# Output weights loaded, split and interleaved over other slots in the last head's period, and a final norm without GpSimd

## What was changed

In the last period the first eight pieces of the output weights are loaded in slots 19, 21, 23, 25, 27, 28, 29 and 30 instead of 19 to 26. They are split in slots 23, 25 to 28 and 30 to 32 instead of 30 to 37, and all later ones one slot earlier than before. Within a slot the splits come behind the steps of the head chains instead of ahead of them. The first split of `mixed` moves from slot 30 to 29. The loads of the residual, the gate row and the last gain (1 MB each), all in slot 34, go to slots 39, 45 and 51. In the last norm the product with the gain leaves GpSimd: VectorE makes it for column chunks 0 and 1 before the row's scale is known, and applies scale and gain in one operation to chunks 2 and 3; ScalarE applies the scale to chunks 0 and 1.

```diff
--- before.py
+++ after.py
@@ -370,6 +370,19 @@
                   [(k, hf) for k in range(FIRST.stop, LAST.start) for hf in range(2)] + \
                   [(k, hf) for hf in range(2) for k in LAST]
 
+        WO_FIRST_LOADS = (19, 21, 23, 25, 27, 28, 29, 30)
+        WO_FIRST_SPLITS = (23, 25, 26, 27, 28, 30, 31, 32)
+
+        def wo_loads(slot):
+            if slot >= 33:
+                return (slot - 25,) if slot - 25 < 2 * KT else ()
+            return (WO_FIRST_LOADS.index(slot),) if slot in WO_FIRST_LOADS else ()
+
+        def wo_splits(slot):
+            if slot >= 37:
+                return (slot - 29,) if slot - 29 < 2 * KT else ()
+            return (WO_FIRST_SPLITS.index(slot),) if slot in WO_FIRST_SPLITS else ()
+
         def wo_lo_place(q):
 
             by_pool = (q + 2) // 3
@@ -516,19 +529,19 @@
                     for k in own_ahead(slot, 2):
                         load_own(KT * m + k)
                     if m == H - 1:
-                        if 19 <= slot < 27:
-                            load_wo(slot - 19)
-                        if slot == 34:
+                        for q in wo_loads(slot):
+                            load_wo(q)
+                        if slot == 39:
                             sp.wait_ge(own_used, KT * H)
                             sp.dma_start(y[:, :], x_own).then_inc(x_again, 16)
+                        if slot == 45:
                             sp.wait_ge(gate_stored, 16 * CHUNKS)
                             sp.dma_start(gate_all[:, :], gate_dram.to_broadcast([P, D])).then_inc(gate_in, 16)
+                        if slot == 51:
                             sp.dma_start(fg_all[:, :], final_g.to_broadcast([P, D])).then_inc(final_g_in, 16)
-                        if slot >= 33 and slot - 33 + 8 < 2 * KT:
-                            load_wo(slot - 33 + 8)
                     chain_loads(m, slot)
-            for ch in range(CHUNKS):
-                sp.wait_ge((y_done_dve, y_done_act)[ch % 2], ch // 2 + 1)
+            for ch in (0, 2, 1, 3):
+                sp.wait_ge((y_done_act, y_done_dve)[ch // 2], ch % 2 + 1)
                 sp.dma_start(out[:, ch * HALF:(ch + 1) * HALF], half(y_scaled, ch)).then_inc(y_stored, 16)
             sp.wait_ge(y_stored, 16 * CHUNKS)
 
@@ -601,20 +614,15 @@
 
                         pool.wait_ge(base_done, SOLVE_OPS * m + 6)
                         pool.memset(g_u[:, :], 0.0).then_inc(u_zero, 1)
-                    if m == H - 1 and 0 <= slot - 30 < 2 * KT and wo_lo_place(slot - 30)[0] is wo_lo_pool:
-                        split_wo(slot - 30)
+                    if m == H - 1:
+                        for q in wo_splits(slot):
+                            if wo_lo_place(q)[0] is wo_lo_pool:
+                                split_wo(q)
                     if slot == 31:
 
                         pool.wait_ge(fox_bias_in, 16 * m + 16)
                         b = blk(rows_bc[:, :], NB - 1)
                         pool.tensor_tensor(b, b, causal_fox[:, :], ALU.add).then_inc(fox_masked, 1)
-
-
-            pool.wait_ge(final_g_in, 16)
-            for ch in range(CHUNKS):
-                pool.wait_ge(y_added, 2 * ch + 2)
-                pool.tensor_tensor(half(y_scaled, ch), half(y[:, :], ch), half(fg_all[:, :], ch), ALU.mult)\
-                    .then_inc(y_gained, 1)
 
 
         @block.tensor
@@ -1112,8 +1120,6 @@
                     first = slot in (KT, 2 * KT)
                     if first:
                         fox(m, slot)
-                    if m == H - 1 and 0 <= slot - 30 < 2 * KT:
-                        split_wo(slot - 30)
                     for s in delta_steps(m, slot):
                         delta(m, s)
                     for s in early_steps(m, slot):
@@ -1121,7 +1127,9 @@
                     if not first:
                         fox(m, slot)
                     if m == H - 1:
-                        if slot == 30:
+                        for q in wo_splits(slot):
+                            split_wo(q)
+                        if slot == 29:
                             act.wait_ge(own_used, KT * m + 12)
                             act.wait_ge(fox_done, m)
                             act.wait_ge(gdn_done, m)
@@ -1142,7 +1150,7 @@
             act.wait_ge(y_norm, 1)
             act.activation(yrstd, yln, ACT.Exp, scale=-0.5).then_inc(y_norm, 1)
             act.wait_ge(y_norm, 2)
-            for ch in range(1, CHUNKS, 2):
+            for ch in range(2):
                 act.wait_ge(y_gained, ch + 1)
                 act.activation(half(y_scaled, ch), half(y_scaled, ch), ACT.Copy, scale=yrstd).then_inc(y_done_act, 1)
 
@@ -1517,8 +1525,6 @@
                 conv_tap_of(0, 0, i)
             for m in range(H):
                 for slot in range(SLOTS):
-                    if m == H - 1 and 0 <= slot - 30 < 2 * KT and wo_lo_place(slot - 30)[0] is wo_lo_dve:
-                        split_wo(slot - 30)
                     if 1 <= slot < TAPS:
                         conv_tap_of(m, 1, slot)
                     if 48 < slot < 48 + TAPS and m < H - 1:
@@ -1539,15 +1545,19 @@
                     if m < CHUNKS and slot == GATE_ROW + 1:
                         gate_bias(m)
                     if m == H - 1:
-                        if slot == 30:
+                        if slot == 29:
                             split_mixed(1, 0, H - 1)
                             split_mixed(2, H, 2 * H - 1)
                         if slot == 48:
                             split_mixed(3, H - 1, H)
                         if slot == 57:
                             split_mixed(4, 2 * H - 1, 2 * H)
+                        for q in wo_splits(slot):
+                            if wo_lo_place(q)[0] is wo_lo_dve:
+                                split_wo(q)
             dve.wait_ge(gate_in, 16)
             dve.wait_ge(x_again, 16)
+            dve.wait_ge(final_g_in, 16)
             for ch in range(CHUNKS):
                 dve.wait_ge(y_ready, ch + 1)
                 dve.tensor_tensor(half(gated[:, :], ch), ps[:, ch, :], half(gate_all[:, :], ch), ALU.mult)\
@@ -1555,12 +1565,15 @@
                 dve.wait_ge(y_added, 2 * ch + 1)
                 yc = half(y[:, :], ch)
                 dve.tensor_tensor(yc, yc, half(gated[:, :], ch), ALU.add).then_inc(y_added, 1)
+                if ch < 2:
+                    dve.wait_ge(y_added, 2 * ch + 2)
+                    dve.tensor_tensor(half(y_scaled, ch), yc, half(fg_all[:, :], ch), ALU.mult).then_inc(y_gained, 1)
             dve.wait_ge(y_sq, CHUNKS)
             dve.tensor_reduce(yss, ysq, AXIS.X, ALU.add).then_inc(y_sum, 1)
             dve.wait_ge(y_norm, 2)
-            for ch in range(0, CHUNKS, 2):
-                dve.wait_ge(y_gained, ch + 1)
-                dve.tensor_scalar(half(y_scaled, ch), half(y_scaled, ch), yrstd, None, ALU.mult).then_inc(y_done_dve, 1)
+            for ch in range(2, CHUNKS):
+                dve.scalar_tensor_tensor(out=half(y_scaled, ch), in0=half(y[:, :], ch), scalar=yrstd,
+                                         in1=half(fg_all[:, :], ch), op0=ALU.mult, op1=ALU.mult).then_inc(y_done_dve, 1)
 
 
 def build_program(nc, shapes):
```

## The computation

```python
mod = silu(c) @ w_ada + b_ada
shift, scale, gate = jnp.split(mod, 3, axis=-1)
h = rmsnorm(x, norm_g) * (1.0 + scale) + shift
fq, fk, fv, fz, ff, gq, gk, gv, gz, ga, gb = split_cols(h @ w_in)
fox_o = forgetting_attention(fq, fk, fv, ff, b_fgate, fox_qn_g, fox_kn_g) * silu(fz)
gdn_o = gated_deltanet(gq, gk, gv, ga, gb, conv_w, A_log, dt_bias, norm_g) * silu(gz)
mixed = concatenate([fox_o, gdn_o])
x = x + gate * (mixed @ w_out)
out = x * rsqrt(mean(x * x) + EPS) * final_g
```

## The kernel as it stood

| | us |
|---|---|
| time, median of 3 runs | 1283.66 (1280.74 to 1305.72) |
| the profiled execution's own time | 1286.86 |
| its span on the slowest core (core 5) | 1285.1 |
| spans of the other cores | 1281.7, 1269.5, 1278.2, 1267.7, 1267.4, 1276.8, 1266.2 |
| TensorE matmul busy, whole span | 1158.4 (90%) |
| VectorE busy | 789.0 (61%) |
| ScalarE busy | 504.9 (39%) |
| GpSimd busy | 418.2 (33%) |
| loading, mean over the span | 123 GB/s |

### Profiler output for the unedited kernel

One profiled execution on the slowest core, in us unless ns is written; L12 is line 12 of the kernel. 1 busy time (PEld: TensorE's weight loads), 2 busy tenths in 40 slices (PEclk: granted clock), 3 DMA queues, 4 the chain that ended last, 5 costly groups with the idle time before them and its releaser, 6 DMA issues.

```text
span 1285.1 us, 16285 instructions; the slowest of 8 cores (1266.2 to 1285.1 us)
## 1 busy us (share of the span) xinstructions
PE 1158.4 (90%) x5952; PEld 964.2 (75%) x5952; DVE 789.0 (61%) x1968; ACT 504.9 (39%) x887; POOL 418.2 (33%) x320
## 2 busy tenths in 40 slices
PE   5376786699999999999999999999999999998796
PEld 3354565687888788888888888888888888887574
DVE  3898976945855585558545852385238623861567
ACT  6676562132424242325232423242324232421645
POOL 1212132421354134412451244124412441242334
PEclk9798897789999999999999999999999999997889
DMA  8989712232144215421443132114211321145464
GB/s 279 319 271 310 262 49 85 91 107 82 48 150 141 90 42 155 140 91 42 144 143 99 42 123 83 49 42 124 82 48 43 123 83 48 43 122 174 150 228 153
DMA packets 61041, 157.48 MB, mean 123 GB/s; under 512 B 7305, under 2 KB 7305, under 8 KB 55457
## 3 DMA queue, kind: packets, MB, share of 16 engines
q1 hardware_dynamic: 60962, 156.44, 37.9%
HBM read 155.30 MB, written 1.12 MB: 122 GB/s over the span
## 4 chain that ended last, share of the span: by engine, by line
PE 72%; DVE 15%; ACT 5%; DMA 5%; issue 2%; POOL 1%; SPq 0%; ACTq 0%; DVEq 0%; POOLq 0%
PE ps L653 47%; PE ps L700 5%; DVE ada L1186 4%; DMA own_raw<-in_w_own 2%; PE ps L697 2%; PE ps L754 2%; PE ps L740 2%; DMA ada<-in_w_mod 2%; PE ps L826 1%; PE ps L750 1%; DVE small L1382 1%; DVE wo_lo L1508 1%; PE ps L814 1%; PE ps L627 1%; PE ps L848 1%
## 5 line engine op out<-in xcount | busy, mean ns | idle before, releaser
L653 PE MATMUL ps<-h_hi,wr_hi 128*128 128x512 f32 x1008 | 342.0, 421 | 36.1 <-DVE h_lo L1199 30.6
L653 PE MATMUL ps<-h_lo,wr_hi 128*128 128x512 f32 x1008 | 318.5, 398 | 0.0
L653 PE MATMUL ps<-h_hi,wr_lo 128*128 128x512 f32 x1008 | 315.4, 394 | 0.0
L567 POOL TENSOR_TENSOR wr_lo<-w_raw,wr_hi 128x512 fp32r<-128x512 f32 x120 | 163.5, 1363 | 454.2 <-ACT wr_hi L914 454.2
L572 POOL TENSOR_TENSOR own_lo<-own_raw,own_hi 128x512 fp32r<-128x512 f32 x128 | 172.0, 1350 | 249.8 <-ACT own_hi L922 249.7
L653 PEld LDWEIGHTS ps<-h_hi,wr_hi 128*128 128x128 f32 x1008 | 176.4, 193 | 70.3 <-issue 51.3
L653 PEld LDWEIGHTS ps<-h_hi,wr_lo 128*128 128x128 f32 x1008 | 192.0, 191 | 44.1
L653 PEld LDWEIGHTS ps<-h_lo,wr_hi 128*128 128x128 f32 x1008 | 192.4, 191 | 43.0
L922 ACT ACTIVATE own_hi<-own_raw 128x512 fp32r<-128x512 f32 x128 | 80.8, 632 | 301.0 <-DMA own_raw<-in_w_own 300.7
L914 ACT ACTIVATE wr_hi<-w_raw 128x512 fp32r<-128x512 f32 x120 | 74.7, 624 | 88.1 <-DMA w_raw<-in_w_main 87.9
L1020 ACT ACTIVATE small<-ps 128x128 f32<-128x128 f32 x64 | 17.7, 277 | 204.5 <-PE ps L769 204.5
(11 more groups left out here) (242 smaller groups left out, 1913.5 us busy)
## 6 DMA issues: line engine op xcount, KB each, us to landing
ada<-in_w_mod SPq DMA_DIRECT2D x32, 1024.0 KB, 14.5
own_raw<-in_w_own SPq DMA_DIRECT2D x128, 256.0 KB, 2.9
w_raw<-in_w_main SPq DMA_DIRECT2D x126, 256.0 KB, 2.5
mixed<-in_w_gate SPq DMA_DIRECT2D x64, 256.0 KB, 3.3
wo_raw<-in_w_out SPq DMA_DIRECT2D x32, 512.0 KB, 5.2
x_rows<-in_x_all SPq DMA_DIRECT2D x8, 1024.0 KB, 16.4
rows_bc<-rows_scratch SPq DMA_DIRECT2D x16, 512.0 KB, 4.4
own_raw<-in_w_main SPq DMA_DIRECT2D x6, 256.0 KB, 10.4
```

The costliest lines, as they stand in the source:

```text
L567: pool.tensor_tensor(wr_lo[:, i % 4, :, :], w_raw[:, i % 4, :, :], wr_hi[:, i % 4, :, :].bitcast(F32), ALU.subtract).then_inc(w_lo, 1)
L653: mm = pe.matmul(half(to, g), w, half(h[:, kt, :], g), start=(kt == 0 and n == 0), stop=(kt == KT - 1 and n == 2))
```

## On the chip

Change in run time: -0.35%.

The changed kernel takes 1278.22 us (median of 13 runs, 1275.82 to 1301.75) against 1283.66 us (median of 13) for the kernel before. The ratio is 0.9965, 95% interval 0.9948 to 0.9981: faster, by 2.4 to 6.7 us and 4.5 us in the middle. I had forecast 11 us. In some runs of either kernel the cores of one half of the chip ran at a lower clock; they are in the medians and ranges, and left out of all ratios and means.

A forecast was written before the change was run, and what follows sets the result against it. The program order of the slots was taken to bind where the change acts. Gains and loss of 3 + 3 + 3 + 2 + 1 - 1 summed to 11 us, all cores alike: 1273 us, 8 in 10 between 1262 and 1284.

The forecast's parts named there:

- Own-token slots, 6 us forecast: Own-token stretch: loads in every second slot remove most of ScalarE's wait; 3 us from full clock, 3 us from the wait.
- The wait that I priced: ScalarE's wait for own-token weights, 39.9 us in all, up to 10.1 us at a time; 3 us counted as gain.
- a loss of 1 us: Output pieces split one or two slots after their load may make ScalarE hold up an own-token split: 1 us lost.
- 1292 us as the worst case: Slots 27 to 32: ScalarE waits for pieces 3 to 7, own-token splits queue, TensorE stalls every slot: about 1292 us.
- First output matmul, 3 us forecast: First output step waited up to 3.2 us for the split of mixed on VectorE; splits from slot 23 on gain 3 us.
- 2 us for the order: Output slots: weight splits put behind the scan's steps, one piece having stood ahead for 2.80 us; estimated gain 2 us.
- a little for the spread 3 MB: Output slots: spreading the 3 MB of loads of slot 34 gains a little more, with no separate figure.
- Last norm, 1 us forecast: Last norm: three shorter adds without GpSimd beside them give 1.7 us, about 0.7 us is taken back; gain 1 us.
- the term of 0.7 us: Last norm: added products for chunks 0 and 1 and the longer last operation take back about 0.7 us.

## Afterwards

### Why the prediction was wrong

The forecast was 1273 us, 11 us faster. The kernel got faster by 4.5 us (ratio 0.9965, 0.9948 to 0.9981). The direction was right, less than half of the size came, and the terms behind it were mostly wrong: that the sign came out owes something to luck, since a gain that I had in the main not counted outweighed two moves of loads that I had counted as gains.

**The main cause of the outcome.** Splitting the first eight output pieces early, in slots 23 to 32 beside the own-token slots, makes the kernel faster, and the two moves of loads in the same change take much of it back: half by the slowest core, some seven tenths by the mean of the cores. The two moves are the first eight output loads spread over slots 19 to 30, and the three 1 MB loads put late, in slots 39, 45 and 51. With all loads put back where they were, the rest of the change reaches a ratio of 0.9930 (0.9910 to 0.9950) and 1263.9 us in the mean of the cores, against 1270.8 us with the moved loads and about 1273.4 us before. With the eight splits put late instead, in slots 29 to 36, the mean of the cores is 1278.0 us, ratio 1.0026, with the moved loads in place: 7.2 us hang on these splits, and the output stage takes 74.0 instead of 69.4 us without them. From these means, moved loads cost 6.9 us and early splits give 7.2 us; an estimated 2.3 us of gain is left for the rest of the change. Early splits were not taken away in a kernel with the loads as before, so their worth there is not measured.

**Own-token slots, 6 us forecast, about 1 to 3 us lost.** The step was that one 512 KB load in every slot starves the own-token weights, and that every second slot would remove most of that. It was read from core 5, the slowest, where the stage took 57.2 us and the clock stood at 0.66 for 20 us. On that core the reading was right, but it does not hold for the kernel: four other cores passed the stage in 44.6 to 45.0 us with the same burst and at a clock of 1.00, and in three more kernels with the burst it took 43.6 to 46.7 us on every core. The spread loads made the stage 49.1 us (47.3 to 50.4 us by core), and with the first eight loads alone put back to slots 19 to 26 it took 44.9 us. The wait that I priced did shrink: on the mean of the cores ScalarE waited 20.4 us for own-token weights in this stage instead of 31.5 us (and 5.2 us for output pieces, which it had not done before). But ScalarE was not what the stage ran behind; TensorE's waits for own-token splits rose from 1.5 to 3.6 us. Two things are seen to cause this. The last three own-token pieces now stand among output loads and landed 4.1 us after their issue on average, against 2.9 us. And a piece loaded in slots 27 to 30 and split early comes one or two slots ahead of its split; ScalarE waited 3.07 us for one, and GpSimd then took 2.37 us for that piece ahead of own-token splits. I had the second as a loss of 1 us, with a stall in every slot and 1292 us as the worst case, and the first not at all. With the loads put back TensorE's waits for own-token splits were 1.1 us, and the stage's mean clock 1.00 instead of 0.95. With the loads spread and the splits late the stage was 49.0 us as well, but partly through a new wait for the scan, so how the loss divides is open. On core 7 of the changed kernel, matmuls of 512 columns started 0.43 us apart after a stop of 3.59 us, and 0.23 us apart before it. The Trainium skill's page TensorE: Matmul & The Clock Gate, in its part on the clock gate, gives the gate two states, 1.2 and 2.4 GHz; the two distances agree with it, and by that page a mean of 0.66 over 20 us is a mixture of the two. Why pieces landed so late on core 5 in that one execution stays open.

**First output matmul, 3 us forecast, 2.8 us measured** (5.1 to 2.3 us on the mean of the cores). The step was that splits made from slot 23 on keep the split of `mixed` from queueing behind the first weight splits on VectorE. The size came, the reason given did not: the stretch stayed at 2.2 us with the first splits put back to slots 29 to 36, so it does not need them to be early. That the number fits is luck. TensorE's waits for the low part of `mixed` fell from 4.4 to 1.7 us on the mean of the cores. My explanation is that `mixed` is now split a slot earlier and, in the kernel with late splits, ahead of the first output piece; it was not tried alone.

**Output slots, 2 us for the order and a little for the spread 3 MB.** The order of splits and chain steps gave nothing: with the old order the stage was 68.0 instead of 69.4 us. I had taken a split of 2.80 us in the chain of waits for removable time. The reading that fits is that behind the chain step it is only done later, and TensorE needs it too: its waits for splits of output weights on VectorE were 3.6 us in the changed kernel and 3.0 us with the old order, against 0.7 us before the change. The spread megabytes had the wrong sign: with the three loads back in slot 34 the stage went from 69.4 to 64.0 us. Early in the output slots the ring of eight covers a block of 3 MB: pieces behind it landed up to 16.2 us after their issue on one core, and ScalarE waited 3.91 us at most for them. Towards the end the slots are short, about 1.6 us each, and on core 7 of the changed kernel, behind a megabyte issued at 1228 us, ScalarE waited 5.20 and 3.11 us for pieces. The last five pieces took 13.0 us to land on the mean of the cores, and 7.0 us with the block in slot 34. The Trainium skill, in DMA: Bandwidth & Descriptors, section on queues, rings and completion order, says that each of the 16 engines takes its descriptors in the order of the ring, though completion isn't strictly in order. The trace agrees with the first half as far as it shows it: a piece issued behind that megabyte landed 14.7 us after its issue, where the median in the output stage of that core is 7.4 us. What I did not count at all is what the early splits give in this stage, 4.6 us.

**Last norm, 1 us forecast, nothing measured.** The step was that three shorter adds give 1.7 us and the products and the longer last operation on VectorE take back 0.7 us. In the kernel before, the norm alone changed 11.1 us to 11.0 us, and the ratio was 0.9999 (0.9974 to 1.0023). The adds got shorter, 0.69 us instead of 1.27 us, as said. The two added products (0.69 us each) and the last two operations (1.42 instead of 0.88 us together) cost 1.9 us (2 x 0.69 and 0.54), more than the 1.7 us that three shorter adds give: the term of 0.7 us was the mis-sized one. The Trainium skill's page SBUF — State Buffer, in its section on the two separate sides, has VectorE and GpSimd take turns at a shared pair of ports, the later one blocked, when a VectorE operation has two SBUF inputs and the GpSimd one reads SBUF. The trace agrees: in the kernel before, the three adds that met a GpSimd product took 1.26 to 1.35 us, and the first, which met none, 0.69 us.

**Why a gain in the mean shows less in the time.** The metric is the slowest core. With the 1 MB loads in slot 34 the mean of the cores fell by 4.6 us, yet the ratio stayed at 0.9969 (0.9932 to 1.0005) beside 0.9965: neighbouring cores were 10.9 us apart instead of 5.9 us. The forecast took all cores as alike. Why they part was not tried.

### What to carry to other kernels

Read a stage on all cores before pricing its waits: the slowest core of one execution may owe its length to something that the other cores do not show. A long wait of an engine that is not what the stage runs behind is no price: ScalarE's fell by 11 us here and the stage grew. Where several streams of loads and splits share engines that work in program order, look at what a moved load then stands in front of: eight loads early and close together were free here, and the same loads later, among the last pieces of the other stream and shortly ahead of their own split, cost about 4 us. Put large loads that are needed late into a stretch where a ring of buffers is full and gives cover, not beside the ring's last pieces, and test each part of such a change alone, since good and bad parts hide each other.

### What the runs showed of the hardware

Neighbouring cores drift apart: the spans of cores 0 and 1, 2 and 3, 4 and 5, 6 and 7 differed by 7.7 to 7.9 us on average in the kernel before, other pairs by 5.8 to 6.2 us. With early splits and the 1 MB loads in slot 34 it was 10.9 and 11.6 us, against 7.6 to 7.7 us for other pairs; in the changed kernel 5.9 against 4.8 us. In the kernel with early splits and all loads as before, one core of such a pair took 59.5 us for the output stage and its neighbour 65.7 us. Why was not tried. I had read the eight cores as eight copies of the same run.
